# Sample tokens' products on column strips, and new queues and banks in the attention stage, in a hybrid decoder step

**Trace summary.** The page is one execution under the profiler, slowest core; times in us unless marked ns, Lnnn a source line. Parts: engine busy times, 40 slices in busy tenths (PEclk is TensorE's granted clock), DMA queues, the critical chain, the costliest instruction groups (busy, mean ns, idle before and its releaser), DMA issues. The chain is left out here.

```text
span 3767.6 us, 44919 instructions
## 1 busy us (share of the span) xinstructions
PE 3344.3 (89%) x14089; PEld 1804.3 (48%) x14089; DVE 2082.4 (55%) x3086; ACT 1048.4 (28%) x2524; POOL 117.7 (3%) x220
## 2 busy tenths in 40 slices
PE   2999999999589888999897599999999999667799
PEld 1444444444244333333333467767677677412343
DVE  1777877787568666887774034434434434313211
ACT  1011111111264544654562122322322332112111
POOL 0000000000100000000000000000000000000000
PEclk8999999999699999999998799999999999877899
DMA  5566666666456455555553500000000000325222
GB/s 211 172 191 194 191 207 194 194 200 191 155 163 211 145 155 160 160 165 166 157 168 117 196 12 11 22 11 11 22 11 17 17 11 17 17 77 159 101 103 74
DMA packets 242862, 448.06 MB, mean 119 GB/s; under 512 B 38337, under 2 KB 69057, under 8 KB 241658
## 3 DMA queue, kind: packets, MB, share of 16 engines
q1 hardware_dynamic: 222410, 412.12, 35.5%
q0 software_dynamic: 5696, 18.88, 1.5%
q10 hardware_dynamic: 14592, 15.24, 1.2%
HBM read 390.16 MB, written 55.98 MB: 118 GB/s over the span
## 5 line engine op out<-in xcount | busy, mean ns | idle before, releaser
L524 PE MATMUL ep_PJ<-ep_w,ep_xT 128*128 128x512 f32 x1792 | 782.1, 595 | 10.4 <-ACT ep_xT L384 10.4
L524 PEld LDWEIGHTS ep_PJ<-ep_w,ep_xT 128*128 128x128 f32 x1792 | 337.7, 191 | 420.3 <-issue 413.9
L1778 PE MATMUL mb_B<-ml_w,mp_xT 128*128 128x512 f32 x1024 | 446.4, 594 | 0.0
L445 DVE TENSOR_TENSOR ep_kpage<-ep_kpage,ep_q_bc 128x1024 f32<-128x1024 f32 x256 | 311.1, 1215 | 130.5 <-DMA ep_kpage<-in_cache_k_dram 130.3
L1036 ACT ACTIVATE at_vpage<-at_vpage,g_scores 128x64 f32<-128x64 f32 x1008 | 253.0, 337 | 258.4 <-DMA at_vpage<-in_cache_v_dram 258.4
L453 DVE TENSOR_REDUCE g_scores<-ep_kpage 128x1024 f32 (+1 forms) x256 | 311.3, 1216 | 11.5 <-DVE ep_kpage L445 3.3
L1133 DVE TENSOR_TENSOR at_acc<-at_acc,at_vpage 128x1024 f32<-128x1024 f32 x240 | 293.7, 1224 | 21.3 <-ACT at_vpage L1036 11.8
L1778 PEld LDWEIGHTS mb_B<-ml_w,mp_xT 128*128 128x128 f32 x1024 | 192.0, 190 | 230.1 <-issue 229.6
L1080 DVE TENSOR_REDUCE at_mpart<-at_S 128x2 f32<-128x1024 f32 (+3 forms) x160 | 170.2, 1064 | 220.1 <-PE at_S L1202 136.1
L1791 PE MATMUL mb_B<-mp_xT,ml_w 128*128 128x128 f32 x2048 | 253.3, 290 | 0.0
L1791 PEld LDWEIGHTS mb_B<-mp_xT,ml_w 128*128 128x128 f32 x2048 | 250.9, 206 | 0.0
(11 more groups left out here) (457 smaller groups left out, 3627.6 us busy)
## 6 DMA issues: line engine op xcount, KB each, us to landing
ep_kpage<-in_cache_k_dram SPq DMA_DIRECT2D x512, 256.0 KB, 2.9
at_vpage<-in_cache_v_dram SPq DMA_DIRECT2D x512, 256.0 KB, 3.0
ep_w<-in_even_w_in_dram SPq DMA_DIRECT2D x8, 1796.0 KB, 30.5
ml_w<-in_odd_w_in_dram SPq DMA_DIRECT2D x24, 512.0 KB
ep_x<-in_x_prompt_dram SPq DMA_DIRECT2D x16, 512.0 KB
scratch_mix<-ep_mixed SPq DMA_DIRECT2D x16, 512.0 KB, 3.0
at_stage<-scratch_mix SPq DMA_DIRECT2D x32, 256.0 KB, 3.8
at_xh<-in_x_prompt_dram POOLq DMA_DIRECT2D x32, 256.0 KB, 3.4
```

The costliest lines, as they stand in the source:

```text
L445: nc.vector.tensor_tensor(kpage[i][:], kpage[i][:], q_bc[r][:].unsqueeze(1).to_broadcast([P, 2, AW]), ALU.mult).then_inc(pr[i], 1)
L524: op = nc.tensor.matmul(BANK[name][:], xT[r][:, k, :], w[:, k, COL[name]:COL[name] + 512], start=k == 0, stop=k == KC - 1)
L1778: op = nc.tensor.matmul(B[banks[m]][:], xT[:, k, :], w[:, k, col + 512 * m:col + 512 * m + 512], start=k == 0, stop=k == KC - 1)
```

**Timings so far.**

| | us |
|---|---|
| median of 3 runs (lowest, highest) | 3759.83 (3758.01, 3762.87) |
| the profiled execution | 3769.57 |
| its span | 3767.6 |
| PE busy, share of the span | 3344.3 (89%) |
| DVE busy | 2082.4 (55%) |
| ACT busy | 1048.4 (28%) |
| POOL busy | 117.7 (3%) |
| mean granted clock of TensorE | 0.937 of full |

**Reference program.**

```
layer 0:  xn = rmsnorm(h);  q,k,v,fg,za,u,vb,zb = split(xn @ w_in)
          att = attention(q, k, v, cumulated log forget gate)     # prompt: causal; sample: over 64 cache pages of 128 rows
          h = h + concat(att * silu(za), gelu(u) * mix(norm(gelu(vb))) * silu(zb)) @ w_out
layer 1:  xc,z,o,ig,fg = split(rmsnorm(h) @ w_in)
          xconv = silu(conv4(xc));  q,k = xconv @ wq, wk per head;  v = xc @ wv per head
          hc, state = mlstm(q, k, v, gates, state)               # sample: one step on 8 x 4 states of 256 x 256
          h = h + ((sigmoid(o) * norm(hc) + skip * xconv) * silu(z)) @ w_out
end:      y = rmsnorm(h)
```

**Patch.** Three things are changed.

**Column strips.** The sample products of [as], [md] and [fi] write different groups of partitions, 32 apart: [as] and [fi] halves at 0 and 32; [md] projection six banks at 32, 64, 0, 0, 96, 32 (`STRIP`) in two groups, four and two; [md] q, k, v at 0, 32, 64 (`QKV`). The loop over the contraction is now outside, the one over the strips inside. [...]

**Queues of the attention stage.** SP issues the six first stage tiles and then nothing but page pairs. V, all later stage tiles and the residual's DMAs are POOL's, step by step: stage tiles up to step i + 2, V, then the residual tiles of step i - 2. The first six stage tiles have a semaphore each.

**First transposes.** The order is k0 to k3, q0, q1, c0 to c3, m. Turns 0 to 9 go to four banks T, Y, O, Z in turn and wait only for the copy of four turns earlier; c1 to c3 are made between the first four `score_queries`.

```
-        turns = [("k", t, 0) for t in range(4)] + [("c", g, 0) for g in range(GR)] + [("q", u, 0) for u in range(2)] + [("m", 0, 0)]
+        turns = [("k", t, 0) for t in range(4)] + [("q", u, 0) for u in range(2)] + [("c", g, 0) for g in range(GR)] + [("m", 0, 0)]
+        def t_bank(e):
+            return (T, Y, O, Z)[e % 4] if e < t_end[0] - 1 else T
...
         def _(sp):
             sp.dma_start(pages[:], io["page_table"]).then_inc(pages_in, 16)
+            for n in range(early):
+                stage_in(sp, n)
+            sp.wait_ge(pages_in, 16)
+            for k in range(PAIRS):
                 if k >= RING:
                     sp.wait_ge(added, k - RING + 1)
...
-            while got < len(loads) and loads[got] < t_end[0]:
-                stage_in(got)
-                got += 1
-            values_in(0)
-            sp.wait_ge(pages_in, 16)
-            for i in range(STEPS + TAIL):
-                while got < len(loads) and loads[got] < t_end[min(i + 3, STEPS + TAIL)]:
-                    stage_in(got)
-                    got += 1
-                if i % 8 == 0 and 1 <= i // 8 < GR:
-                    values_in(i // 8)
-                for k in range(min(PAIRS, (pair_end[i - 1] if i else 0) + RING * (i > 0)), min(PAIRS, pair_end[i] + RING)):
-                    page_pair(k)
...
+            values_in(0)
             residual_in(0)
             residual_in(1)
-            for y in range(2 * NT):
-                pool.wait_ge(h_ready, y + 1)
...
+            for i in range(STEPS + TAIL):
+                while got < len(loads) and loads[got] < t_end[min(i + 3, STEPS + TAIL)]:
+                    stage_in(pool, got)
+                    got += 1
+                if i % 8 == 0 and 1 <= i // 8 < GR:
+                    values_in(i // 8)
+                lag = 2 if i < STEPS else 0
+                for y in range(last_y[max(0, i - lag)] if i != STEPS else last_y[i - 2], last_y[i + 1 - lag] if i >= lag else 0):
+                    residual_out(y)
+                    if y + 2 < 2 * NT:
+                        residual_in(y + 2)
...
-                if e:
+                T = t_bank(e)
+                if t_end[0] - 1 > e >= 4:
+                    pe.wait_ge(evac, e - 3)
+                elif e >= 4:
                     pe.wait_ge(evac, e)
...
-            for e in range(t_end[0] - 1):
+            for e in range(t_end[0] - GR):
                 turn(e)
             for n in range(first[1]):
                 score_queries(n)
+                if n + 1 < GR:
+                    turn(t_end[0] - GR + n)
...
+                step.wait(act, "move")
+                nc.scalar.activation(moved, S1[32:32 + NB, 1, :], ACT.Copy).then_inc(step.sem, 1)
...
-                nc.vector.tensor_tensor(xs, xs, S1[0:NB, :, :].rearrange("p a n -> p (a n)"), ALU.add).then_inc(step.sem, 1)
+                nc.vector.tensor_tensor(xs[:, 0:512], xs[:, 0:512], S1[0:NB, 0, :], ALU.add)
+                nc.vector.tensor_tensor(xs[:, 512:D], xs[:, 512:D], moved, ALU.add).then_inc(step.sem, 1)
...
-                for m in range(2):
-                    for k in range(KC):
-                        op = nc.tensor.matmul(S1[0:NB, m, :], sT[:, k, :], w_out[:, k, 512 * m:512 * m + 512], start=k == 0, stop=k == KC - 1)
+                for k in range(KC):
+                    for m in range(2):
+                        op = nc.tensor.matmul(S1[32 * m:32 * m + NB, m, :], sT[:, k, :], w_out[:, k, 512 * m:512 * m + 512],
+                                              start=k == 0, stop=k == KC - 1)
...
+            STRIP = (32, 64, 0, 0, 96, 32)
+            QKV = (0, 32, 64)
...
-                for j in range(6):
+                for group in ((2, 0, 1, 4), (3, 5)):
                     for k in range(KC):
-                        nc.tensor.matmul(B[1 + j][0:NB, :], xT[:, k, :], w[:, k, 512 * j:512 * j + 512], start=k == 0, stop=k == KC - 1)
+                        for j in group:
+                            nc.tensor.matmul(B[1 + j][STRIP[j]:STRIP[j] + NB, :], xT[:, k, :], w[:, k, 512 * j:512 * j + 512],
+                                             start=k == 0, stop=k == KC - 1)
...
-                for j, (src, wt_) in enumerate(((cT, wq), (cT, wk), (xcT, wv))):
-                    for h in range(CH):
-                        for c in range(2):
+                for h in range(CH):
+                    for c in range(2):
+                        for j, (src, wt_) in enumerate(((cT, wq), (cT, wk), (xcT, wv))):
...
+                if n == NB:
+                    wait_stage(act, q["projected"], t)
+                    nc.scalar.activation(y[r][0:n, 512:D], O[2 * r + 1][32:32 + n, :], ACT.Copy).then_inc(moved, 1)
...
+                    for k in range(KC):
+                        for m in range(2):
+                            op = nc.tensor.matmul(O[2 * r + m][32 * m:32 * m + n, :], yT[r][:, k, 0:n], w[:, k, 512 * m:512 * m + 512],
+                                                  start=k == 0, stop=k == KC - 1)
```

More of the change, by code:

```diff
@@ L902, in attend, with stage_in @@
         block = main.enter_context(nc.Block())
+        early = sum(e < t_end[0] for e in loads)
+        first_in = [s.sem(f"first_in{n}") for n in range(early)]
+        def stage_in(eng, n):
+            kind, t, half = turns[loads[n]]
+            landed = first_in[n] if n < early else staged[n % 4]
+            if n >= 4:
+                eng.wait_ge(turned, loads[n - 4] + 1)
+            if kind == "q":
+                g, hp = t // HP, t % HP
+                eng.dma_start(stage[n % 4][:].rearrange("p (t c) -> p t c", t=4),
+                              io["q_prompt"][512 * g:512 * g + 512, P * hp:P * hp + P].rearrange("(t p) c -> p t c", p=P)).then_inc(landed, 16)
+            else:
+                source = {"k": io["k_prompt"], "x": io["mix_scratch"][:, AW * half:AW * half + AW]}[kind]
+                eng.dma_start(stage[n % 4][:], source[t * P:(t + 1) * P, :]).then_inc(landed, 16)
+        last_y = [0]
+        for i in range(STEPS + TAIL):
+            last_y.append(last_y[-1] + len(y_at[i]))
         @block.sync
@@ L1183, in turn @@
                     n = load_no[e]
-                    pe.wait_ge(staged[n % 4], 16 * (n // 4 + 1))
+                    if n < early:
+                        pe.wait_ge(first_in[n], 16)
+                    else:
+                        pe.wait_ge(staged[n % 4], 16 * len(range(early + (n - early) % 4, n + 1, 4)))
                     for c in range(4):
@@ L1304, in attend @@
             s2 = Scope(nc, st2, "as")
-            step = Chain(s2.sem("step"), "order turn pick total add_self inverse self_v add_v norm gate turn_y yT project residual".split())
+            step = Chain(s2.sem("step"), "order turn pick total add_self inverse self_v add_v norm gate turn_y yT project move residual".split())
             load, stored = s2.sem("load"), s2.sem("stored")
@@ L1310, in attend @@
             rows, xs, vs, own = yA[0][0:NB, 0:2, :].rearrange("p a n -> p (a n)"), yA[1][0:NB, 0:2, :].rearrange("p a n -> p (a n)"), stage[0][0:NB, :], stage[1][0:NB, :]
+            moved = stage[2][0:NB, :]
             sT = PT[0][:, 0, 0:KC * NB].rearrange("p (k b) -> p k b", b=NB)
@@ L2178, in finish @@
         out = s.sems("o0 o1")
+        moved = s.sem("moved")
         q = s.sems("turned yT projected summed ssq msq rstd normed")
@@ L2265, in body @@
                 dve.wait_ge(out[f"o{r}"], (pair + LEAD) * 16)
+                if n == NB:
+                    dve.wait_ge(moved, 1)
                 for m in range(2):
-                    op = nc.vector.tensor_tensor(o[r][0:n, 512 * m:512 * m + 512], h[r][0:n, 512 * m:512 * m + 512], O[2 * r + m][0:n, :], ALU.add)
+                    part = O[2 * r + m][0:n, :] if n == P or m == 0 else y[r][0:n, 512:D]
+                    op = nc.vector.tensor_tensor(o[r][0:n, 512 * m:512 * m + 512], h[r][0:n, 512 * m:512 * m + 512], part, ALU.add)
                 op.then_inc(q["summed"], 1)
@@ L2293, in body @@
                 wait_stage(pe, q["summed"], t, back=2)
-                for m in range(2):
+                if n == P:
+                    for m in range(2):
+                        for k in range(KC):
+                            op = nc.tensor.matmul(O[2 * r + m][:], yT[r][:, k, :], w[:, k, 512 * m:512 * m + 512], start=k == 0, stop=k == KC - 1)
+                else:
                     for k in range(KC):
-                        op = nc.tensor.matmul(O[2 * r + m][0:n, :], yT[r][:, k, 0:n], w[:, k, 512 * m:512 * m + 512], start=k == 0, stop=k == KC - 1)
+                        for m in range(2):
+                            op = nc.tensor.matmul(O[2 * r + m][32 * m:32 * m + n, :], yT[r][:, k, 0:n], w[:, k, 512 * m:512 * m + 512],
+                                                  start=k == 0, stop=k == KC - 1)
                 op.then_inc(q["projected"], 1)
```

28 lines of the change are left out of this document (16 added, 12 removed).

**Outcome.** New time over old: 0.9841, so faster.

The changed kernel takes **3697.73 us** (median of 4 runs, 3690.34 to 3703.49), the one before beside it 3759.55 (4 runs); the ratio is 0.9841, 95% interval 0.9822 to 0.986, or 60 us less (53 to 67). The two medians themselves are 61.8 apart. A second series of the same kernel on the chip of later experiments gave 3700.44 against 3756.26: 0.9849 (0.9836 to 0.9862), 57 us less. The forecast was 3705 with 55 us less.

A forecast was written before the change was run, and what follows sets the result against it. PE was taken to lead the attention stage and to run in line with other engines in the sample parts. Savings of 46.6 + 7.5 + 3 = 57.1 us, less 2, gave 55: 3759.8 - 55 = 3705 us, range 3690 to 3722.

The forecast's parts named there:

- [md] projection: Layer-1 sample part: the six-bank projection on strips takes 16.3 us instead of 43.74, saving 27.4 us.
- [as] with copy: Attention stage's sample output projection: strips save 6.9 us; less ACT's added copy and what goes with it, net 6.1.
- last tile with copy: End of the kernel, sample rows: strips take 6.9 us instead of 13.9; less copy and hop, net 6.3 saved.
- part 1: Column strips in the sample products of three places: 46.6 us saved in all.
- part 2: First transposes of the attention stage: turns no longer wait for copies, first scores earlier; 7.5 us, between 6 and 8.
- part 3: Attention stage's queues: loads moved from SP to POOL save 3 us, between -5 and 26; 2 more taken off for waits.
- argument on the lead: POOL's queue in the attention stage: loads are issued four to five steps early, 24 us of lead, so its waits stay hidden.
- A: Rival on the strips: two-member groups don't overlap, 20.7 us of the saving are missing, 3726 us; chance 0.07.
- E: Rival on the strips: they don't overlap at all in the new places and the copies cost 1.4, 3753 us; chance 0.03.
- C: Rival on the attention stage: pages gain more, each of 61 moved loads had stood before a page, 3680 us; chance 0.09.
- D: Rival on POOL's queue: stage loads behind residual tiles stall PE 8.2 us at each of 24 half tiles, 3902 us; chance 0.05.
- B: Rival on the attention stage: pages bound it, not PE, so its earlier start is lost in waits, 3713 us; chance 0.10.

The follow-up runs named there:

- e5: Changed kernel with the new loop order in the layer-1 sample part but all its products there on rows 0 to 7 again, without strips; 3738.51 us, run once.
- e1: Kernel before with only the column strips in the sample tokens' products, attention stage as before; 3712.16 us, ratio 0.9884.
- e3: Kernel before with only the new order and four banks of the first transposes, loads on the old queue; 3751.15 us, ratio 0.9984.
- e4: Kernel before with only the later stage tiles and V moved to GpSimd's queue, first transposes as before; 3755.79 us, ratio 0.9996.
- e2: Kernel before with only the attention stage's changes (first transposes and queues), no strips; 3745.48 us, ratio 0.9969.
- e12: The changed kernel run once more, unaltered, on the chip of the other experiments; 3700.44 us.
- e10: Changed kernel without lead on GpSimd's queue: stage tiles issued at their own step, residual tiles at once; 3794.67 us, ratio 1.0107 to the kernel before.
- e7: Changed kernel with the layer-1 projection's six banks in three groups of two strips instead of four and two; 3706.78 us, run once.
- e11: Changed kernel loading only 64 of 512 columns of each cache page after the first five pairs, a probe with wrong results; 3666.29 us, ratio 0.9757.
- e8: Changed kernel with the convolution's three old rows multiplied and summed on VectorE during the layer-1 projection instead of after it; 3689.38 us, ratio 0.982.
- e9: e8 plus the work needing only the first strip group moved under the second, and the gates' chain beside q, k, v; 3677.83 us, ratio 0.9786.
- e6: Changed kernel with all strips but the old loop order in [md] and [as], one bank's eight products after the other; 3733.16 us, run once.

**Why the prediction was right, point by point.**

| term | forecast | the two first profiles | experiments |
|---|---|---|---|
| [md] projection | 27.4 | 43.74 - 16.59 = 27.2 | e5: 42.9 without strips |
| q, k, v | 6.8 | 13.4 - 6.4 = 7.0 | |
| [as] with copy | 6.1 | 17.93 - 10.53 = 7.4 | |
| last tile with copy | 6.3 | 15.2 - 9.1 = 6.1 | |
| part 1 | 46.6 | 47.7 | e1: 43.6 (38 to 49) |
| part 2 | 7.5 | 15.26 - 7.19 = 8.1 | e3: 6.0 (3.0 to 9.4) |
| part 3, with the 2 given back | 1 | inside the scatter | e4: 1.5 (-2.3 to 5.3) |
| sum | 55 | 79.1 | 57 and 60 |

- **The strips' price.** "Two instructions' pitch per slice, with two to four members" held: 0.43 us per instruction of 512 columns at full clock, for groups of two ([as], [fi]) and four ([md]); the groups of three (q, k, v) have 256 columns and the same 0.43 at half clock. In [fi], at full clock throughout, the 16 products take 7.04 us, half of before's 13.9. The Trainium skill ("TensorE: Matmul & The Clock Gate", "Measured speedup vs the span model") gives three column strips a speedup of 2.38. By it the sum of part 1 would be an estimated 39, which e1's interval also holds. The timeline decides, and it agrees with the forecast's reading, not with that factor.
- **The half clock.** The forecast took the time lost to it as fixed (2.9 us in [as]). After, it was less: four pitches of 0.85 in [as], 1.7 us, and that is most of the 1.3 us by which this term was better than forecast. It is no merit of the strips: the same 32 instructions without strips took 16.7 us in before, but 15.9, 15.7 and 15.3 in e2, e3 and e4; with strips and the new order 8.6 to 9.1 in all runs. The profile that the forecast read had the largest loss.
- **First transposes.** The scores came 7.19 us after the first key tile's turn instead of 15.26, in e12 7.9 (1014.27 - 1006.34). The signs named were there: q0 landed at 1009.49 (forecast 1010), and c0's copy is what the scores wait for. The forecast priced POOL's issue of V and of a query tile at 0.59 us, with a bound of 2.4; they take 0.76 to 0.82 for V and 0.75 for a query tile (POOL row above, and 754 ns in the list of that line's instructions). That is hidden, as forecast.
- **Queues.** The waits for stage tiles are gone, SP's wait for DVE is as long as ever (375 us, forecast above 300), and most of the gain is given back at the exponential. The forecast's 3 - 2 fits this in kind; its size, 1 us, lies inside e4's interval, which also holds nothing at all. e10 shows that its argument on the lead was the one that mattered.
- **The rivals.** A is out by the two-member groups of [as] and [fi] and by e7, E by e1 and e5. C is out by e4. D is out for this kernel and true without the lead. B was half right: the pages do cost this stage some 30 us (e11), more than "PE leads" suggested, but they didn't swallow the earlier start (e3).
- **What the prediction missed** is between executions: 12 to 13 us of scatter in the attention stage. The median of before moved from 3759.8 to 3756 between series, and the offset of 9.7 us between profile and median was no constant: after, the profiled run was the fastest of its four.
- **How much is luck.** By the medians part 1 came out 3 us under its forecast (43.6 for 46.6) and the attention stage 3 us over it (11.7 for 8.5). Both forecasts lie inside the measured intervals, so the mechanisms are borne out and the agreement of the sum to a few us is finer than the runs can show.

**What to carry to other kernels.**

Products with few rows belong on column strips, contraction outside and strips inside. In float32, count two matmul instructions' pitch per slice and group, whatever the group's size up to four. Look afterwards at what the shorter product uncovers on the other engines, which here was worth another 20 us (e8, e9). Loads moved behind an in-order queue that waits for landings need a lead longer than that wait: with two steps of lead PE had no such stalls here, without it the kernel was 94 to 97 us slower. When a change in one stage is judged by one pair of profiles, look at the same stage in executions that don't have the change before naming a cause, and compare PE's busy time and clock before its waits.

**What the runs showed of the hardware that was not expected.**

- **TensorE starts matmuls out of program order across strips, past up to four that stand before them on another strip.** The description of the engines at the head ("runs it in order") is too simple for TensorE. It is seen at the seams of e6 and e7 above, and most plainly at the end of e6's projection, where the gates' small products (line 2148, strip 0) stand behind the last bank's (line 2145, strip 32) in program order:

```profile
3323.69 1.88 PE L2145 MATMUL mb_B<-ml_w,md_xT 128*8 128x512 f32 x4
...
3324.99 0.55 PE L2148 MATMUL mb_B<-ml_w,md_xT 128*8 128x8 f32 x16
3325.41 1.45 PE L2145 MATMUL mb_B<-ml_w,md_xT 128*8 128x512 f32 x3
...
3327.03 0.59 ACT L2006 ACTIVATE md_xc<-mb_B 8x512 f32<-8x512 f32 x1 [37.47 <-PE mb_B L2148]
```

All 16 small ones have started and ended by 3325.54, while three of the last bank's are still to start (starts are recorded, ends are modelled). ACT, which waits for the increment on the last small product, starts at 3327.03, after the last bank's end at 3326.86: the increment came in program order although the work did not. The Trainium skill ("TensorE: Matmul & The Clock Gate", "The mechanism") calls matmuls strictly first in, first out in start and end; here the starts are not, and only its conclusion, that one increment on the last instruction is enough, agrees with this trace.
- **Two executions of the same code can have the clock at different levels in the same stretch** (0.76 and 0.50 in e12's comparison), worth 4 us in 20; and over the whole attention stage 0.94 and 0.95 go with 930.1 and 920.3 us of PE's busy time (before and e1).
